# The first expert matrix loaded in two transfers of 4 MB instead of four of 2 MB

**Trace summary.** One profiled execution on the slowest core, in us unless ns is written; L12 is line 12 of the kernel. 1 busy time (PEld: TensorE's weight loads), 2 busy tenths in 40 slices (PEclk: granted clock), 3 DMA queues, 4 the chain that ended last, 5 costly groups with the idle time before them and its releaser, 6 DMA issues.

```text
span 1117.9 us, 13681 instructions
## 1 busy us (share of the span) xinstructions
PE 1045.1 (93%) x5479; PEld 499.1 (45%) x5479; DVE 313.0 (28%) x611; ACT 132.4 (12%) x249; POOL 45.4 (4%) x102
## 2 busy tenths in 40 slices
PE   6789999999999999999999999999999999999996
PEld 5678855344444444444444444444444433333532
DVE  3566333222222222222222222222222222212123
ACT  5422321000000000000000000000000000000002
POOL 6204000000000000000000000000000000000000
PEclk9989999999999999999999999999999999999998
DMA  9932458599999999999999999999999999999991
GB/s 285 365 86 98 174 203 357 243 422 425 427 429 430 428 427 430 428 427 430 429 427 430 427 429 429 427 429 429 427 429 429 428 429 429 429 429 428 427 423 42
DMA packets 48437, 422.46 MB, mean 378 GB/s; under 512 B 10018, under 2 KB 21282, under 8 KB 22978
## 3 DMA queue, kind: packets, MB, share of 16 engines
q1 hardware_dynamic: 41760, 421.28, 90.5%
q10 hardware_dynamic: 6658, 0.92, 0.6%
HBM read 421.14 MB, written 1.05 MB: 378 GB/s over the span
## 4 chain that ended last, share of the span: by engine, by line
PE 56%; DMA 39%; ACTq 2%; ACT 1%; DVE 1%; issue 1%; POOL 0%; SPq 0%; DVEq 0%; POOLq 0%
DMA w_ring<-in_w_dram 39%; PE psum L1406 24%; PE psum L1436 9%; PE psum L1175 6%; PE psum L1375 5%; PE psum L1297 2%; PE psum L1453 2%; PE psum L1197 1%; ACT arena L685 1%; PE psum L1400 1%; ACTq L616 1%; PE psum L1391 1%; ACTq L613 1%; PE psum L1219 0%; PE psum L1160 0%
## 5 line engine op out<-in xcount | busy, mean ns | idle before, releaser
L1406 PE MATMUL psum<-w_ring,arena 128*64 128x512 f32 x2016 | 443.6, 595 | 15.1 <-DMA w_ring<-in_w_dram 15.1
L1406 PEld LDWEIGHTS psum<-w_ring,arena 128*64 128x64 f32 x2016 | 140.9, 137 | 298.9 <-issue 257.7
L1436 PE MATMUL psum<-w_ring,arena 128*64 128x512 f32 x1024 | 225.3, 592 | 1.3 <-ACT arena L675 1.3
L1034 DVE TENSOR_SCALAR arena<-psum 128x512 f32<-128x512 f32 x32 | 22.1, 692 | 474.7 <-PE psum L1406 474.7
L1436 PEld LDWEIGHTS psum<-w_ring,arena 128*64 128x64 f32 x1024 | 72.7, 137 | 147.0 <-issue 145.0
L1375 PEld LDWEIGHTS psum<-arena,xn 128*128 128x128 f32 x1024 | 116.8, 192 | 25.3 <-issue 25.3
L1375 PE MATMUL psum<-arena,xn 128*128 128x64 f32 x1024 | 121.3, 277 | 0.5 <-DVE arena L1015 0.5
L1051 DVE TENSOR_TENSOR h<-h,psum 128x1024 f32<-128x1024 f32 x62 | 72.9, 1218 | 142.2 <-PE psum L1453 142.2
L1453 PE MATMUL psum<-arena 64*128 64x512 f32 x248 | 61.9, 616 | 21.3 <-ACT arena L685 21.0
L681 ACT ACTIVATE arena<-arena 128x512 f32<-128x512 f32 x32 | 20.2, 630 | 465.5 <-DVE arena L1034 465.5
L1175 PE MATMUL psum<-arena,w_ring 128*128 128x256 f32 x224 | 50.3, 382 | 0.0
(11 more groups left out here) (255 smaller groups left out, 497.8 us busy)
## 6 DMA issues: line engine op xcount, KB each, us to landing
w_ring<-in_w_dram SPq DMA_DIRECT2D x186, 2048.0 KB, 23.7
w_ring<-in_w_in_dram SPq DMA_DIRECT2D x11, 1024.0 KB, 13.3
w_ring<-in_w_dram SPq DMA_DIRECT2D x8, 1024.0 KB, 5.1
w_ring<-in_w_out_dram SPq DMA_DIRECT2D x4, 1024.0 KB, 11.7
arena<-in_w_dram SPq DMA_DIRECT2D x3, 1024.0 KB, 7.0
h<-in_x_dram SPq DMA_DIRECT2D x2, 512.0 KB, 4.6
spare<-in_w_dram SPq DMA_DIRECT2D x1, 1024.0 KB, 7.4
out_dram<-xn SPq DMA_DIRECT2D x2, 512.0 KB, 2.7
```

The costliest lines, as they stand in the source:

```text
L1034: dve.tensor_scalar(glu, pairs[:, :, 0], LIMIT, None, ALU.min).then_inc(glu_ready, 1)
L1406: last = pe.matmul(psum[g * SLOTS:(g + 1) * SLOTS, 3 + q, :], xe[:, k, :], w[:, g * F + q * 512:g * F + (q + 1) * 512], start=False, stop= ...
L1436: last = pe.matmul(psum[g * SLOTS:(g + 1) * SLOTS, 5, :], actT[:, k % 4, (k // 4) * SLOTS:(k // 4 + 1) * SLOTS], w2_ring[:, b, k, g * 512: ...
```

**Old kernel.**

- time, median of 3: 1123.14 us (1119.05 to 1123.72)
- profiled execution, its own time: 1119.57 us
- its span in the trace: 1117.9 us
- TensorE matmul busy: 1045.1 us (93%)
- VectorE / ScalarE busy: 313.0 us / 132.4 us
- bytes read from memory: 421.14 MB, 378 GB/s over the span
- transfers of 2 MB: 186

**Computes.**

```python
logits = xt @ w_router + b_router                  # (256, 32)
top_val, top_idx = lax.top_k(logits, 4)
gate = softmax(top_val)
...
hh = xb @ w1[e] + b1[e]                            # w1[e]: 1024 x 2048 f32, 8 MB
glu = minimum(hh[:, 0::2], 7.0)
lin = clip(hh[:, 1::2], -7.0, 7.0)
act = glu * sigmoid(1.702 * glu) * (lin + 1.0)
return act @ w2[e] + b2[e]                         # w2[e]: 1024 x 1024 f32, 4 MB
```

**Change tried.** Rows of w1 are grouped in fours for each partition instead of in twos, so a partition's part of a transfer is one run of 32 KB in memory, and a transfer fills four ring slots. There are two semaphores for w1 instead of four. The single-chunk loads of the first two experts keep their size of 1 MB and take their rows by the new grouping; the columns of the tokens and `row_gain` are permuted to match. In the steady loop SyncE now waits for four used chunks for each transfer, and TensorE waits before chunks 0 and 4. The loads of w2 stay as they were.

```diff
--- before.py
+++ after.py
@@ -217,7 +217,7 @@
         nstrict, need, negtop, gsum, ginv = cols(2), cols(2), cols(2), cols(2), cols(2)
         nmax, over = cols(1), cols(3)
         first_gain, moe_gain, ss_rest = cols(KC), cols(KC), cols(1)
-        row_gain = cols(KC).rearrange("p (a j) -> p a j", j=2)
+        row_gain = cols(KC).rearrange("p (a j) -> p a j", j=4)
 
         last_ss = cols(4)
         squares = arena[:, 0:2 * D].rearrange("p (c n) -> p c n", c=TC)
@@ -229,7 +229,7 @@
         ff_in, b1_in, late_in = sem("ff_in"), sem("b1_in"), sem("late_in")
         block_in = [sem(f"block_in{n}") for n in range(NB)]
         wout_in = [sem(f"wout_in{n}") for n in range(4)]
-        w1_in = [sem(f"w1_in{a}") for a in range(KC // 2)]
+        w1_in = [sem(f"w1_in{a}") for a in range(2)]
         early_in = [sem(f"early_in{k}") for k in range(EARLY)]
         w2_in = [[sem(f"w2_in{b}_{g}") for g in range(2)] for b in range(2)]
         finalgain_in, out_done = sem("finalgain_in"), sem("out_done")
@@ -284,8 +284,8 @@
         w_out_v = w_out[0].rearrange("(k p) n -> p k n", p=P)
 
 
-        w1_v = w1[0].rearrange("e (a p j) n -> e p a j n", p=P, j=2)
-        w1_pair = w1[0].rearrange("e (a p j) n -> e p a (j n)", p=P, j=2)
+        w1_v = w1[0].rearrange("e (a p j) n -> e p a j n", p=P, j=4)
+        w1_half = w1[0].rearrange("e (a p j) n -> e p a (j n)", p=P, j=4)
         w2_half = w2[0].rearrange("e (g p j) n -> e p g (j n)", p=P, j=4)
 
         def block_sb(n):
@@ -319,17 +319,17 @@
                     sp.wait_ge(score_max, FOX_H)
                     sp.wait_ge(lvl_taken, NL + 1)
                     for n in (0, 1):
-                        sp.dma_start(w1_early[n], w1_v[0, :, n // 2, n % 2, :]).then_inc(early_in[n], 16)
+                        sp.dma_start(w1_early[n], w1_v[0, :, n // 4, n % 4, :]).then_inc(early_in[n], 16)
                 sp.wait_ge(proj_done, 4 + k)
-                sp.dma_start(w1_ring[:, k, :], w1_v[1 if k < EARLY else 0, :, k // 2, k % 2, :]
-                             ).then_inc(w1_in[k // 2], 16)
+                sp.dma_start(w1_ring[:, k, :], w1_v[1 if k < EARLY else 0, :, k // 4, k % 4, :]
+                             ).then_inc(w1_in[k // 4], 16)
             sp.wait_ge(pv_mm, FOX_H)
-            sp.dma_start(w1_early[2], w1_v[0, :, 1, 0, :]).then_inc(early_in[2], 16)
+            sp.dma_start(w1_early[2], w1_v[0, :, 0, 2, :]).then_inc(early_in[2], 16)
 
 
             sp.wait_ge(hgT_mm, 1)
             def w1_slots(a):
-                return w1_ring[:, 2 * a:2 * a + 2, :].rearrange("p k n -> p (k n)")
+                return w1_ring[:, 4 * a:4 * a + 4, :].rearrange("p k n -> p (k n)")
 
             def w2_slots(b, g):
                 return w2_ring[:, b, 4 * g:4 * g + 4, :].rearrange("p k n -> p (k n)")
@@ -340,14 +340,14 @@
             for g in range(2):
                 sp.dma_start(w2_slots(1, g), w2_half[1, :, g, :]).then_inc(w2_in[1][g], 16)
             sp.wait_ge(logit_mm, TC)
-            sp.dma_start(w1_early[3], w1_v[0, :, 1, 1, :]).then_inc(early_in[3], 16)
+            sp.dma_start(w1_early[3], w1_v[0, :, 0, 3, :]).then_inc(early_in[3], 16)
 
             def load_w1(i):
 
                 e = i % E
-                for a in range(KC // 2):
-                    sp.wait_ge(w1_used, KC * (i - 1) + 2 * a + 2)
-                    sp.dma_start(w1_slots(a), w1_pair[bass.ds(e, 1), :, a, :].rearrange("e p n -> (e p) n")
+                for a in range(2):
+                    sp.wait_ge(w1_used, KC * (i - 1) + 4 * a + 4)
+                    sp.dma_start(w1_slots(a), w1_half[bass.ds(e, 1), :, a, :].rearrange("e p n -> (e p) n")
                                  ).then_inc(w1_in[a], 16)
 
             def load_w2(i, b):
@@ -359,9 +359,8 @@
                                  ).then_inc(w2_in[b][g], 16)
 
 
-            for a in range(EARLY // 2, KC // 2):
-                sp.wait_ge(w1_used, 2 * a - EARLY + 2)
-                sp.dma_start(w1_slots(a), w1_pair[1, :, a, :]).then_inc(w1_in[a], 16)
+            sp.wait_ge(w1_used, KC - EARLY)
+            sp.dma_start(w1_slots(1), w1_half[1, :, 1, :]).then_inc(w1_in[1], 16)
             sp.wait_ge(count_ready, 1)
             extra = sp.value_load(extra_pairs[0:1, 0:1], min_val=0, max_val=(PASSES - 1) * E // 2)
             pairs = extra + E // 2
@@ -607,7 +606,7 @@
                 if s in SLOT_HEAD:
                     head_exp(SLOT_HEAD[s])
                 if s == 5:
-                    act.dma_start(row_gain, norm_moe[0].rearrange("(a p j) -> p a j", p=P, j=2)
+                    act.dma_start(row_gain, norm_moe[0].rearrange("(a p j) -> p a j", p=P, j=4)
                                   ).then_inc(late_in, 16)
                     act.dma_start(wr_sb[:, :, :], w_router[0].rearrange("(k p) e -> p k e", p=P)).then_inc(late_in, 16)
                     act.dma_start(br_sb[:, :], b_router[0].partition_broadcast(P)).then_inc(late_in, 16)
@@ -642,8 +641,8 @@
 
             def scaled_rows(c):
                 act.wait_ge(rstd2, c + 1)
-                act.activation(xn[:, c, :].rearrange("t (a j p) -> t a p j", j=2, p=P),
-                               h[:, c, :].rearrange("t (a p j) -> t a p j", j=2, p=P), ACT.Copy,
+                act.activation(xn[:, c, :].rearrange("t (a j p) -> t a p j", j=4, p=P),
+                               h[:, c, :].rearrange("t (a p j) -> t a p j", j=4, p=P), ACT.Copy,
                                scale=rstd[:, c:c + 1]).then_inc(xn2_ready, 1)
 
             act.wait_ge(h1_ready, 1)
@@ -1055,8 +1054,7 @@
 
             def gained(k, n, bank):
 
-                pairs = (n + 1) // 2
-                gain = row_gain[:, k // 2:k // 2 + pairs, :].rearrange("p a j -> p (a j)")
+                gain = row_gain.rearrange("p a j -> p (a j)")[:, k:k + n]
                 return dve.tensor_tensor(xe[:, k:k + n, :], psum[:, bank, k * SLOTS:(k + n) * SLOTS].rearrange(
                     "p (k s) -> p k s", s=SLOTS), gain.unsqueeze(2).to_broadcast([P, n, SLOTS]), ALU.mult)
 
@@ -1420,8 +1418,8 @@
             def up_ring(i, chunks):
                 for k in chunks:
 
-                    if k % 2 == 0:
-                        pe.wait_ge(w1_in[k // 2], 16 * i + 16 if k < EARLY else 16 * i + 32)
+                    if k % 4 == 0:
+                        pe.wait_ge(w1_in[k // 4], 16 * i + 48 if k < EARLY else 16 * i + 64)
                     up_chunk(k, w1_ring[:, k, :], k == KC - 1)
 
             def down(i, b, loaded, reuse=True):
@@ -1472,7 +1470,7 @@
             gather_chunks(0, (6, 7), 6).then_inc(gather_first, 1)
             for k in range(EARLY, KC):
                 pe.wait_ge(xe_first, k // 2 - 1)
-                pe.wait_ge(w1_in[k // 2], 32)
+                pe.wait_ge(w1_in[k // 4], 64)
                 up_chunk(k, w1_ring[:, k, :], False)
             gather_chunks(0, range(4), 7).then_inc(gather_mm, 1)
             pe.wait_ge(xe_ready, 1)
```

**Estimate beforehand.** The weight stream was taken to bound the kernel in the program's second half. About 3.4 us at the stream's start and 3.4 us at its end were summed to 6.9 us (0.6%), giving 1129.5 us, range 1121 to 1133 us.

**Outcome.** Change in run time: +0.26%.

The kernel became slightly slower: 1124.59 us against 1121.9 us, medians of 20 runs each, a ratio of 1.0026 with a 95% interval of 1.0017 to 1.0035 (the ratios in this document are estimates of their own and can differ in the last digits from the quotient of two medians, which here is 1.0024). The medians are 2.7 us apart, where 6.9 us had been forecast. The profiled execution took 1123.97 us (1119.57 us before).

The account below looks back on a forecast made before the run.

Parts of the forecast that it names:

- The start of the stream: First load of expert 2: waits for two more used chunks, so all the stream bounds comes about 3.4 us later.
- The last stretch: After TensorE's last wait for weights: four chunks left to compute and not two, 3.4 us more.
- the coarser wait: In the steady loop: costs nothing, as TensorE still reaches the wait about 1 us ahead of the data.
- The rate of the stream: Weight stream in the second half: larger transfers run at the same 428 GB/s, 12.58 MB in 29.37 us.
- the strongest way to the other side: Weight stream: 32 KB runs faster than 16 KB, period 0.29 us shorter, about 8 us back, time 1122 us.

**Why the prediction missed.**

**The main cause of the outcome.** The change did three things, of which two cost and one gave back. The weights are streamed from memory by one queue, expert after expert. This stream starts 3.5 us later; the last stretch, after TensorE's last wait for weights, is 3.4 us longer; and between them the stream gains 4.2 us, because it needs 29.21 us for an expert and not 29.37. The sum in the traces is 2.7 us, with 1.7 us of a lower clock in the trace of the kernel after left out. The medians of 20 runs are 2.7 us apart as well (1121.9 and 1124.59 us); that they agree to the tenth is partly luck, as single runs of one kernel lie up to 5.4 us apart. The forecast had the first two terms and not the third.

**The start of the stream, forecast 3.4 us later: right.** The first load of expert 2 needs buffers that expert 1 has used, and waiting for four chunks (a chunk is 128 rows of the first matrix) instead of two moved its issue from 206.1 to 209.7 us. With this coarser issue alone in the kernel before, it moved by 4.15 us, of which 0.7 us was an earlier stage of that execution, and the last wait for weights, 817 us further on, ended 4.07 us later. Here the late start was carried to the end. The forecast gave two chunks 3.4 to 3.8 us, the larger figure from a stage whose eight chunks took 15.08 us and not 13.73. That excess is a lower clock in the stage's first 4 us, before the two chunks in question, so 3.8 us was never the price.

**The last stretch, forecast 3.4 us longer: right.** The last transfer of an expert's first matrix lands at the same byte, but now four chunks are left to compute behind it (7.1 us) and not two (3.65 us). With the coarser wait of TensorE alone, the stretch grew from 95.0 to 98.4 us. (The median of that kernel is 6.7 us above before and not 3.4; its four slower runs of six had a lower mean clock and were not traced.) In the trace of the kernel after the stretch is 100.0 us, of which 1.7 us are a spell of a lower clock. In the loop itself the coarser wait costs nothing, also as forecast: TensorE needs 28.2 us for an expert and the stream 29.2.

**The rate of the stream, forecast to stay at 428 GB/s: wrong, and this is the step that failed.** A period went from 29.37 to 29.21 us (12.58 MB in it, 428.4 to 430.7 GB/s), and over some 27 periods that is 4.2 us. The forecast named faster long runs as the strongest way to the other side, at an assumed 0.29 us a period or about 8 us, which is nearly twice what was measured, and put the gain at nothing in its sum without a reason. With transfers of 4 MB but runs of 16 KB the period was 29.37 us again, so the gain belongs to the length of a run (the unbroken piece of memory that one partition receives) and not to the size of a transfer. With transfers of 2 MB and runs of 8 KB it was 29.67 us. The price can be worked out: from 8 to 16 KB each of the 16 DMA engines is spared 32 runs of the first matrix for an expert, and the period falls by 0.30 us, 9.3 ns a run; from 16 to 32 KB it is spared 16 runs, and the period falls by 0.16 us, 9.8 ns a run. These counts take the runs as spread evenly over the 16 engines, and they do not tell whether the price belongs to a run as such or to the distance between neighbouring partitions' data, which changed with it. The trace of the kernel before had no saturated stretch with a second run length from which to read the price, and the forecast took "unknown" for "none".

The Trainium skill, page "DMA: Bandwidth & Descriptors", section "Bandwidth", puts the floor of a 4 KB transfer issued from GpSimd down to its minimum of 64 packets, about 10.5 ns for each. The 9.3 and 9.8 ns here are of that size, but they are counted for each run on each engine, in a full stream issued from SyncE, so no run here shows that the two are the same cost. The same page, section "Specifications", gives 435 GB/s as the ceiling of the fabric. The fastest stream measured here, 430.7 GB/s, is just below it. As an estimate, the stream of the kernel before, with its 48 runs for each engine and expert (32 of the first matrix, 16 of the second) at 9.8 ns taken out of a period of 29.37 us, would move 12.58 MB in 28.90 us, which is 435 GB/s; the runs of the second matrix were not varied.

**The base.** The forecast of 1129.5 us less its own sum of 6.9 us is 1122.6 us. That is not the median of three runs that was known, 1123.14 us, with which the sum would have come to 1130.0 us, and the forecast gives no reason for it. Twenty runs of the kernel before gave 1121.9 us. So of the 4.9 us between 1129.5 forecast and 1124.59 measured, 0.7 us is the base and 4.2 us is the stream.

**What to carry to other kernels.**

This larger transfer was two changes in one: longer runs, which made a saturated stream faster by 9 to 10 ns for each run spared on each engine, between runs of 8 and 32 KB, and coarser synchronisation, which was paid once where the stream starts and once where it ends, by the work on the extra part of a transfer. The two can be had apart: transfers of 4 MB with runs of 16 KB paid at both ends and gained nothing. Price the first from the count of runs for each DMA engine, multiply it by the periods in which the stream sets the pace, and set it against the two ends. Here 4.2 us stood against 6.9 us. By these numbers, as an estimate that no run tested, the same long runs would win without the coarser waits at the two ends, or over a stream more than 1.6 times as long.

**What the runs showed of the hardware.**

Run length still counts at 16 KB: 424 GB/s with runs of 8 KB for the first matrix (12.58 MB in 29.67 us), 428.4 with 16 KB and 430.7 with 32 KB, with the second matrix at 16 KB in all of them.

TensorE's clock can fall while it is busy. In two of six traces (the change, and the coarser issue alone) the granted clock fell at about 1054 to 1055 us, with TensorE busy in all of the 10 us before: to a mean of 0.57 over 4 us in the one, to 0.64 and 0.51 over two stretches of 4 us in the other. It cost 1.7 and 3.3 us. The fall came right behind, or during the last of, eight matmuls that contract over 32 partitions only (3.6 us in all). In the four other traces, the kernel before among them, the same matmuls ran at a clock of 1.00 and were followed by one. That these matmuls cause the fall was not tested.

A second spell comes earlier, where TensorE has waited about 2 us for VectorE (198.1 to 200.1 us in the kernel before). In five of six traces the clock is lower for some 4 us behind that wait, and costs 1.7 us; in the sixth, with the same wait, it stays at 1.00 there. It delays the start of the weight stream, and so counts to the end. Such spells are as large as the effect of this change, so a single pair of traces has to be cleared of them before its spans are compared. Medians are not free of them either. Of 14 runs of the kernel before on one chip, eight with a mean clock of 0.990 or 0.991 took 1119.05 to 1120.80 us, and six with 0.987 or 0.988 took 1122.06 to 1124.31 us; of the 20 runs of the changed kernel one took 1119.94 us and the others 1123.46 to 1125.17 us. Whether the change makes such spells more frequent stays open.
